# Output projection of a hybrid decoder step: first tile by weight row block, sample rows in one operand in the middle, last tile in two halves

## What was changed

The order of the 17 tiles becomes a list `turns`: prompt tiles 0 to 7, then the sample tile, then prompt tiles 8 to 15. A loop variable `p` is the place in the order, `t = turns[p]` the tile.

- In tile 0, PE does both column halves of a weight row block before it waits for the next block. Before, it went through all 8 blocks for the first half and then through all 8 for the second.
- The low part of the sample rows is written by DVE into columns 32 to 39 of the `y_hi` buffer whose columns 0 to 7 hold the high part. One operand of 40 columns then yields both in one product: PSUM rows 0 to 7 hold the high part's result, rows 32 to 39 the low part's, and the rows between hold what the buffer had there. Two products (by `w_hi` and by `w_lo`) stand where three stood, 32 for the tile instead of 48, and low by low is added as well. DVE has to add the two groups of rows: per half a copy, an addition, the gate and the residual.
- The last tile in the order (a prompt tile now) is gated, added and stored in two halves of 512 columns; `mm`, `gated` and `added` count halves. PE's wait for `gated` is made per half.
- DVE waits for the gates before the low parts of the second tile instead of at the first gating.

The core of the diff:

```diff
+MID, LO_AT = 8, 32
...
+        pair = sb("pair_s", [NS, D], F32)
...
-        rows = [P] * NC + [NS]
+        turns = list(range(MID)) + [NC] + list(range(MID, NC))
+        rows = [NS if t == NC else P for t in turns]
...
-                pool.wait_ge(z["y_split"], t - 1)
+                pool.wait_ge(z["y_split"], turns.index(t - 2) + 1)
...
+            for half in range(2):
+                sp.wait_ge(z["added"], 2 * NC + half + 1)
+                sp.dma_start(k.io["y_prompt"][0, (NC - 1) * P:NC * P, halves[half]],
+                             y_out[:, NC % NR, halves[half]]).then_inc(out_r[NC % NR], 16)
...
-                if t >= 2:
-                    act.wait_ge(z["mm"], t - 1)
+                if p >= 2:
+                    act.wait_ge(z["mm"], 2 * (p - 1))
...
-            for t in range(NC + 1):
-                r = rows[t]
-                pe.wait_ge(z["y_split"], t + 1)
-                if t >= 2:
-                    pe.wait_ge(z["gated"], t - 1)
+            def products(p, half, i):
+                bank, c = k.ps[:, 2 * (p % 2) + half, :], halves[half]
+                if turns[p] == NC:
+                    both = y_hi[:, p % 2, i, 0:LO_AT + NS]
+                    m.matmul(bank[0:LO_AT + NS], both, w_hi[:, i, c], start=(i == 0), stop=False)
+                    last = m.matmul(bank[0:LO_AT + NS], both, w_lo[:, i, c], start=False, stop=(i == KT - 1))
+                else:
+                    hi, lo = y_hi[:, p % 2, i, :], y_lo[:, p % 2, i, :]
...
+            pe.wait_ge(z["y_split"], 1)
+            for i in range(KT):
+                pe.wait_ge(z["w_split"], i + 1)
                 for half in range(2):
-                    bank, c = k.ps[0:r, 2 * (t % 2) + half, :], slice(half * 512, (half + 1) * 512)
+                    products(0, half, i)
+            for p in range(1, NC + 1):
+                pe.wait_ge(z["y_split"], p + 1)
+                for half in range(2):
+                    if p >= 2:
+                        pe.wait_ge(z["gated"], 2 * (p - 2) + half + 1)
                     for i in range(KT):
-                        if t == 0:
-                            pe.wait_ge(z["w_split"], i + 1)
...
+                        products(p, half, i)
...
+                    low = y_hi[:, p % 2, a:b, LO_AT:LO_AT + NS] if t == NC else y_lo[:, p % 2, a:b, :]
+                    last = v.tensor_tensor(low, src, y_hi[:, p % 2, a:b, 0:r].bitcast(F32), ALU.subtract)
...
+                if p == NC or turns[p] == NC:
+                    steps = halves
+                else:
+                    steps = [slice(0, 1024)]
+                for n, c in enumerate(steps):
+                    dve.wait_ge(z["mm"], 2 * p + (n + 1) * 2 // len(steps))
...
+                    if turns[p] == NC:
+                        link(v.tensor_copy(pair[:, c], banks[LO_AT:LO_AT + NS]))
+                        link(v.tensor_tensor(pair[:, c], banks[0:NS], pair[:, c], ALU.add))
+                        v.tensor_tensor(out, pair[:, c], gate_s[:, c], ALU.mult).then_inc(z["gated"], 1)
+                    else:
+                        v.tensor_tensor(out, banks, gate_p[:, c], ALU.mult).then_inc(z["gated"], 2 // len(steps))
```

More of the change, by code:

```diff
@@ L2940, in hi_y @@
                 for src, a, b in split(t):
-                    last = nc.scalar.copy(y_hi[:, t % 2, a:b, 0:r], src)
+                    last = nc.scalar.copy(y_hi[:, p % 2, a:b, 0:r], src)
                 last.then_inc(z["y_hi_done"], 1)
@@ L2953, in _ @@
             m = nc.tensor
-            for t in range(NC + 1):
-                r = rows[t]
-                pe.wait_ge(z["y_split"], t + 1)
-                if t >= 2:
-                    pe.wait_ge(z["gated"], t - 1)
-                for half in range(2):
-                    bank, c = k.ps[0:r, 2 * (t % 2) + half, :], slice(half * 512, (half + 1) * 512)
-                    for i in range(KT):
-                        if t == 0:
-                            pe.wait_ge(z["w_split"], i + 1)
[L2964 to L2968, removed]
+            def products(p, half, i):
[6 more added lines that the diff above has]
+                    hi, lo = y_hi[:, p % 2, i, :], y_lo[:, p % 2, i, :]
+                    m.matmul(bank, hi, w_hi[:, i, c], start=(i == 0), stop=False)
+                    m.matmul(bank, hi, w_lo[:, i, c], start=False, stop=False)
+                    last = m.matmul(bank, lo, w_hi[:, i, c], start=False, stop=(i == KT - 1))
+                if i == KT - 1:
+                    last.then_inc(z["mm"], 1)
+            pe.wait_ge(z["y_split"], 1)
+            for i in range(KT):
+                pe.wait_ge(z["w_split"], i + 1)
+                for half in range(2):
+                    products(0, half, i)
[4 more added lines that the diff above has]
+                        pe.wait_ge(z["gated"], 2 * (p - 2) + half + 1)
+                    for i in range(KT):
+                        products(p, half, i)
         @block.vector
@@ L2972, in _, with lo_y @@
             v = nc.vector
[L2974 to L2976 removed]
+            link = chain(dve, z["link"])
+            def lo_y(p):
+                dve.wait_ge(z["y_hi_done"], p + 1)
+                t, r = turns[p], rows[p]
                 for src, a, b in split(t):
[L2978 to L2979 removed]
+                    low = y_hi[:, p % 2, a:b, LO_AT:LO_AT + NS] if t == NC else y_lo[:, p % 2, a:b, :]
+                    last = v.tensor_tensor(low, src, y_hi[:, p % 2, a:b, 0:r].bitcast(F32), ALU.subtract)
                 last.then_inc(z["y_split"], 1)
@@ L2985, in _ @@
                 v.tensor_tensor(w_lo[:, i, :], w_raw[:, i % NWO, :], w_hi[:, i, :].bitcast(F32), ALU.subtract).then_inc(z["w_split"], 1)
[L2986 to L3001, removed]
+            dve.wait_ge(g_in, 32)
@@ new lines, in _ @@
+            for p in range(NC + 1):
+                if p < NC:
+                    lo_y(p + 1)
+                r = rows[p]
+                if p >= NR:
+                    dve.wait_ge(out_r[p % NR], 16 * (p // NR))
+                if p == NC or turns[p] == NC:
[4 more added lines that the diff above has]
+                    dve.wait_ge(z["mm"], 2 * p + (n + 1) * 2 // len(steps))
+                    first = 2 * (p % 2) + n
+                    banks = k.ps[:, first:first + 2 // len(steps), :].rearrange("p b n -> p (b n)")
+                    out = y_out[0:r, p % NR, c]
+                    if turns[p] == NC:
[4 more added lines that the diff above has]
+                        v.tensor_tensor(out, banks, gate_p[:, c], ALU.mult).then_inc(z["gated"], 2 // len(steps))
+                    dve.wait_ge(z["gated"], 2 * p + (n + 1) * 2 // len(steps))
+                    dve.wait_ge(x_r[p % NR], 16 * (p // NR + 1))
+                    v.tensor_tensor(out, out, x_in[0:r, p % NR, c], ALU.add).then_inc(z["added"], 2 // len(steps))
```

23 lines of the change are left out of this document (14 added, 9 removed).

## The computation

```python
out = jnp.concatenate([y_a, y_b, y_c, y_d], axis=-1) @ lp['w_out']   # (rows, 1024) @ (1024, 1024)
x = x + ada_gate[:, None] * out                                      # gate per group, residual added
```

## Where the time went without the edit

| | |
|---|---|
| time, median of 3 runs | 1861.63 us (1855.62, 1861.63, 1862.37) |
| the profiled execution: its time | 1857.69 us |
| its span in the trace | 1856.1 us, so 1.6 us lie around the span |
| PE busy, share of the span | 1701.3 us, 92% |
| DVE, ACT, POOL busy | 1058.1, 634.2, 136.5 us |
| mean granted TensorE clock | 0.914 of full speed |
| waits of PE for DVE in the output stage | 10.8 us in 3 waits, the longest 7.9 us |

### Profiler output for the unedited kernel

The page is one execution under the profiler, slowest core; times in us unless marked ns, Lnnn a source line. Parts: engine busy times, 40 slices in busy tenths (PEclk is TensorE's granted clock), DMA queues, the critical chain, the costliest instruction groups (busy, mean ns, idle before and its releaser), DMA issues. The chain is left out here.

```text
span 1856.1 us, 23079 instructions
## 1 busy us (share of the span) xinstructions
PE 1701.3 (92%) x8230; PEld 1255.7 (68%) x8230; DVE 1058.1 (57%) x2049; ACT 634.2 (34%) x1145; POOL 136.5 (7%) x237
## 2 busy tenths in 40 slices
PE   6799999999999999997688795899999999959998
PEld 1587877877787778773576694444545545858886
DVE  0378766865686568655258666655555542843332
ACT  3424435332633263225151462333333332120010
POOL 3111110000000000000131000000000001100000
PEclk9799999999999999999689655999999997559999
DMA  8637675454545474545272101101001002424331
GB/s 277 204 108 232 219 247 193 158 188 174 199 156 191 168 198 157 199 170 175 60 214 86 38 22 39 44 20 34 12 6 29 1 1 60 140 101 132 126 125 58
DMA packets 142832, 230.27 MB, mean 124 GB/s; under 512 B 14502, under 2 KB 95559, under 8 KB 142278
## 3 DMA queue, kind: packets, MB, share of 16 engines
q1 hardware_dynamic: 114627, 160.72, 27.3%
q0 software_dynamic: 16560, 54.86, 8.1%
q10 hardware_dynamic: 11531, 13.22, 2.3%
HBM read 175.01 MB, written 56.15 MB: 125 GB/s over the span
## 5 line engine op out<-in xcount | busy, mean ns | idle before, releaser
L665 PE MATMUL ps<-h_hi,w_hi 128*128 128x512 f32 x832 | 338.2, 406 | 0.0
L667 PE MATMUL ps<-h_lo,w_hi 128*128 128x512 f32 x832 | 326.2, 392 | 0.0
L666 PE MATMUL ps<-h_hi,w_lo 128*128 128x512 f32 x832 | 325.7, 391 | 0.0
L2317 PE MATMUL ps<-pT,values 128*65 128x512 f32 x412 | 212.4, 598 | 0.0
L2381 ACT ACTIVATE pT<-ps 128x512 f32<-128x512 f32 x206 | 123.0, 597 | 259.6 <-PE ps L2304 158.8
L2462 DVE TENSOR_REDUCE part_max<-ps 128x1 f32<-128x512 f32 (+3 forms) x211 | 140.6, 676 | 111.9 <-PE ps L2339 52.8
L1056 DVE SCALAR_TENSOR_TENSOR c_acc<-c_u,par,c_acc 128x512 f32<-128x512 f32 x240 | 180.2, 751 | 7.0
L665 PEld LDWEIGHTS ps<-h_hi,w_hi 128*128 128x128 f32 x832 | 157.3, 189 | 36.0 <-issue 6.4
L667 PEld LDWEIGHTS ps<-h_lo,w_hi 128*128 128x128 f32 x832 | 157.0, 189 | 34.1
L666 PEld LDWEIGHTS ps<-h_hi,w_lo 128*128 128x128 f32 x832 | 157.5, 189 | 32.7 <-issue 2.9
L2965 PE MATMUL ps<-w_out_hi,y_hi 128*128 128x512 f32 (+1 forms) x272 | 107.9, 397 | 10.8 <-DVE w_out_lo L2985 10.8
(11 more groups left out here) (637 smaller groups left out, 2945.8 us busy)
## 6 DMA issues: line engine op xcount, KB each, us to landing
w_hi<-split_weights SPq DMA_DIRECT2D x78, 512.0 KB, 3.7
w_lo<-split_weights SPq DMA_DIRECT2D x78, 512.0 KB, 4.7
w_raw<-in_w_in SPq DMA_DIRECT2D x26, 512.0 KB, 4.6
split_weights<-w_hi POOLq DMA_DIRECT2D x26, 512.0 KB, 5.6
split_weights<-w_lo POOLq DMA_DIRECT2D x26, 512.0 KB, 6.4
x_in<-in_x_prompt SPq DMA_DIRECT2D x4, 2048.0 KB, 11.2
tm<-in_x_prompt SPq DMA_DIRECT2D x16, 512.0 KB, 4.5
out_y_prompt<-y_out SPq DMA_DIRECT2D x16, 512.0 KB, 2.8
```

Of the source, the lines that this page charges most:

```text
L665: m.matmul(out, w_hi[:, b, kk, :], hh[:, kk, :], start=(kk == 0), stop=False)
L666: m.matmul(out, w_lo[:, b, kk, :], hh[:, kk, :], start=False, stop=False)
L667: return m.matmul(out, w_hi[:, b, kk, :], hl[:, kk, :], start=False, stop=(kk == KT - 1))
L2317: m.matmul(k.ps[0:VW, 5 + b, :], k.va[:, t, b, :], pT[:, i % NPT].rearrange("p h q -> p (h q)"), start=first, stop=end).then_inc(z["pv_don ...
```

## Expected

The last stage was taken to end when PE got through its products, plus a tail. Terms of 4.9, 3.6 and 0.55 us summed to 9.05, say 9.1 us, giving a forecast of 1851 us, range 1846 to 1856.

## Measured

Run time went down by 0.5%.

Six runs of the changed kernel have a median of 1849.77 us (1848.30 to 1852.95), six of the kernel before beside them 1859.84 us (1855.62 to 1862.37). The ratio is 0.995, with a 95% interval of 0.9938 to 0.9961: 7 to 12 us faster. The forecast was 1851 us, with a sum of 9.1 us to be saved.

A forecast was written before the change was run, and what follows sets the result against it.

The forecast's parts named there:

- nearly even: Whole kernel: chance 0.55 of being faster by over 0.5%, 0.42 of the same, 0.03 of slower.
- Term 1: Tile 0 of the last stage: doing both column halves per weight block ends it 4.9 us earlier.
- ACT's and DVE's work on weights does not depend on PE, so the blocks' times stay: Tile 0: step put at nothing, the weight blocks being ready at the same times as before.
- each is there just before it is needed: Tile 0: blocks 5 to 8, ready 1664.90 to 1669.9, come in time for PE's products.
- the two bounds of the term, 3.0 and 6.2: Tile 0: least and most gain in us, by where a 3.4 us low-clock stretch falls in new or old order.
- Term 2: Sample tile: 32 products instead of 48 save 3.6 us of PE; its place in the middle costs nothing.
- I see no reason for another step: Sample tile: products with a 40-row operand start 0.2267 us apart, like those of 8 or 128.
- The rival of a stall there: Behind the sample tile: PE stands 4.7 us for the next operand, time 1855.3; chance 0.09, shared with no sample-tile gain.
- Term 3: Tail behind the last product: 0.55 us saved, DVE's instructions 1.05 us shorter, the larger store 0.5 us longer.
- the line between 32 and 512 KB: Last store: from 1.8 us for 32 KB and 2.8 for 512 KB, 256 KB takes 2.25, +0.5 us.
- a fall of the clock in the new order of tile 0: Rival in tile 0: clock falls as PE waits for blocks, term 1 shrinks to 3.0 us, time 1852.5; chance 0.14.
- the clock stay low: Rival from tile 0 on: clock stays at 0.50; held to 1704, 9.5 us slower, 1869 us; chance 0.03.

The follow-up runs named there:

- the clock alone: Eight more products on constants, read by nothing, at the stage's start, against the changed kernel; tile 0 13.97 us, ratio 0.9959 to the kernel before.
- the loads alone: Weight blocks 5 to 7 loaded at the stage's start into unused output buffers, against the changed kernel; tile 0 13.29 us, ratio 0.9958 to the kernel before.
- both together: Eight products on constants plus the early weight loads, against the changed kernel; tile 0 12.50 us, ratio 0.9938 to the kernel before.
- taken further: Both edits plus six more products on constants and block 8 loaded early, against the changed kernel; tile 0 11.00 us, ratio 0.9927 to the kernel before.

## Review

### Why the prediction was right

**The sum.** It held: 8.8 us in the two profiles against 9.05, 10.1 us between the medians with an interval that holds both, and 1849.8 us inside the range, 1.2 under the forecast. That it held so closely is in part luck: the three terms were off by -0.4, -0.2 and +0.3 us, which partly cancel. The median of before came out at 1859.84, next to the middle of the four executions that the forecast was set from (1859.7). Faster by over 0.5% or the same was called nearly even, and the ratio fell on the line.

**Term 1, 4.9 us; measured 4.51.** The mechanism is shown by doing it alone and by undoing it. What was off is a step put at nothing, "ACT's and DVE's work on weights does not depend on PE, so the blocks' times stay": they did not. Block 5 came over 1 us later in every profiled execution of the new order with the old loads than in either of the old order, so "each is there just before it is needed" failed at block 5, and PE stood for it. Against that, the clock rose 5.1 us after the first product in the changed kernel, where 5.8 was assumed from before. (The working also counts 13.8 products as done at 1663.9; the rows of before give 13.3, which is worth 0.1 us.) Five more executions of the new order with the old loads and no products on constants gave 13.58 to 13.87 us, next to the 13.6 that was worked out. The old order gave 18.51 and 19.73: the two bounds of the term, 3.0 and 6.2, were the right kind of thing to carry, and the difference between 8.8 and 10.1 may come from executions like the second. Two profiles cannot show how often that is.

**Term 2, 3.6 us; measured 3.41.** "I see no reason for another step" was wrong by 6 ns a product: 0.2333 for an operand of 40 columns, where the same products over 128 columns took 0.2266. The place in the middle cost PE nothing, with the 3.4 us to spare that were worked out. The rival of a stall there had its mechanism right and its price too low: 4.7 us were given, 6.9 were measured, because the clock also fell while PE stood.

**Term 3, 0.55 us; measured 0.86.** DVE's part came as worked out (1.41 us). The store was mis-sized: the line between 32 and 512 KB gave +0.5 us for 256 KB, and SP's last wait grew by 0.2. The four waits seen behind the last issue are 1.2 us for 16 KB and 1.5 for 32 KB, both of 8 rows, and 1.7 for 256 KB and 2.3 for 512 KB, both of 128 rows; size and shape change together from 32 to 256 KB, so these runs do not part them. The estimate that the prediction worked out from the section "Anatomy of one DMA" of "DMA: Bandwidth & Descriptors" in the Trainium skill is 0.53 us for that step; the page fits it to transfers issued from GpSimd, while these stores are issued by SP, and the measured 0.2 us decides.

**The rivals.** No profiled execution showed a fall of the clock in the new order of tile 0, even where PE stood 2.3 us between two runs of products at the high clock, and in none did the clock stay low: it was 1.00 from 6 us after tile 0's first product to tile 1's. The section "HAM oscillation" of "TensorE: Matmul & The Clock Gate" in the Trainium skill describes such falls, for groups of matmuls with waits between them. They show here in the old order, in both of its profiled executions, where PE stood twice for some 1.4 to 1.6 us with three products between, and where PE stood 4.3 us.

### What to carry to other kernels

Where an engine waits for operands that come one by one, let it do everything that each operand allows before it waits for the next; then ask for the next bound at once, since of two bounds that lie side by side each gives little until both are moved (here the clock alone gave 0.03 us, the loads alone 0.7, both together 1.5 and, taken further, 3.0). Work that goes into the middle of a pipeline is free only if what the next step needs stands ahead of it in every queue, and a stall of TensorE costs more than its length when the clock falls with it. Where executions differ by more than the effect, cut the trace at moments that the change cannot touch and compare the stretches. And what a change does not touch can still move: the weight blocks' transfer landed later when only PE's order was changed, so such times are worth reading again in the new trace before they are taken as given.

### What the runs showed of the hardware that was not expected

- A product with a loaded operand of 40 columns started 0.2333 us after the one before it, with 8 or 128 columns 0.2267 (512 columns moving, clock 1.00). That it goes with the width is shown; why was not settled.
- The clock fell from 1.00 to 0.50 while PE stood 4.3 us, and some 5 us of work behind it ran at the low clock. It also fell at PE's second stand in the old order of tile 0, 1.4 us long with three products between it and the first. It stayed at 1.00 where PE stood 2.3 us behind 24 products.
- Products on constants, bf16, with results that nothing reads, brought the clock's rise forward: from 5.1 us behind tile 0's first product in the changed kernel to 0.7 and 2.0 us behind it (eight of them, two kernels), and to about 1 us ahead of it (fourteen).
- The transfer of weight block 5, issued at the same distance from PE's first product, was waited for 4.46 to 4.86 us by ACT with PE's new order of tile 0 and 3.33 and 3.41 us with the old. Why was not settled.
